# Gated-factor sums on GpSimd, later silus and w2 sums, and another order of loads in the feed-forward part of a hybrid decoder layer

## The edit

Pair 0's four sums of gated blocks move from DVE to GpSimd, and its store waits for those. Pair 0's silu of C11 gets a place of its own (`silu0`), so that it no longer waits for the last store of the factors. The silu of C22 moves from step P7 to P3 and that of C12 from P3 to P4. The w2 sums of step 11 are made and stored in pass w = 1 instead of w = 0. In the w2 stage loads of eight chunks instead of four are issued ahead of the last store of pair 1, the residual is read back in eight DMAs of a tile instead of two of four, at other places, and the samples' product in P1 of the second half stands behind the main products of each chunk, except the last chunk.

```diff
+GATED = [4, 8]
...
+        silu0 = tensor(ffn, "silu0", [P, PAIR_N[0]])
...
+        def silu_place(p, part):
+            if p == 0 and part == C11:
+                return silu0[:]
+            return sil[p][:, part, :]
...
+        def pieces_at(s, w):
+            first = 2 * w - (2 if isinstance(s, int) and s == LEAD + 5 else 0)
+            return [k for k in (first, first + 1) if 0 <= k < pieces_of(s)]
...
             def store_gated(s, p):
-                sp.wait_ge(gat_dve[p], s * 8 + (8 - 8 * LEAD * p))
+                if p == 0:
+                    sp.wait_ge(s_og, s * 4 + 5)
+                else:
+                    sp.wait_ge(gat_dve[p], s * 8 + (8 - 8 * LEAD * p))
...
-                    for k in range(2 * w, min(pieces, 2 * w + 2)):
+                    for k in pieces_at(s, w):
                         store_piece(s, k)
-                    for k in range(2 * w + 2, min(pieces, 2 * w + 4)):
-                        load_piece(s, k)
+                    for k in pieces_at(s, w):
+                        if k + 2 < pieces:
+                            load_piece(s, k + 2)
...
-            for v in range(AHEAD):
+            for e in range(2):
+                sp.wait_ge(pc_st[e], 8 * N_PIECE)
+            for v in range(AHEAD + RAWS):
                 load_chunk(v)
             store_gated(N_SEQ - 1, 1)
-            for e in range(2):
-                sp.wait_ge(pc_st[e], 8 * N_PIECE)
             sp.wait_ge(xp_st, 48)
+            sp.wait_ge(prod_pe[1], 14 * GROUPS)
...
-            for v in range(AHEAD, N_CHUNK):
+            for v in range(AHEAD + RAWS, N_CHUNK):
                 load_chunk(v)
-                if v == 5:
-                    sp.wait_ge(prod_pe[1], 14 * GROUPS)
-                    sp.dma_start(x2[:, 0], xd[0:4].rearrange("t p d -> p t d")).then_inc(x2_ld[0], 16)
-                if v == 9:
+                if 8 <= v < 12:
+                    load_x2(0, (2, 3, 0, 1)[v - 8])
+                if v == 15:
...
+            c11, c12, c21, c22 = (sil[0][:, e, :] for e in range(4))
+            s1, s2, s4 = (gsum[0][:, e, :] for e in range(3))
+            for g in range(GROUPS):
+                if g:
+                    pool.wait_ge(g_st[0], 16 * g)
+                pool.wait_ge(gat_dve[0], 4 * g + 3)
+                nc.gpsimd.tensor_tensor(s1, c12, c22, ALU.add).then_inc(s_og, 1)
+                pool.wait_ge(s_og, 4 * g + 2)
+                nc.gpsimd.tensor_tensor(s2, s1, c11, ALU.subtract).then_inc(s_og, 1)
+                nc.gpsimd.tensor_tensor(c12, c11, c12, ALU.subtract).then_inc(s_og, 1)
+                pool.wait_ge(s_og, 4 * g + 4)
+                pool.wait_ge(gat_dve[0], 4 * g + 4)
+                nc.gpsimd.tensor_tensor(s4, c21, s2, ALU.subtract).then_inc(s_og, 1)
...
                 elif b == P7:
...
                     nc.scalar.activation(bank_of(p, BANK_G), bank_of(p, BANK_E), ACT.Copy).then_inc(seed_g[p], 1)
-                    if w == 0:
-                        act.wait_ge(c22_dve[p], m + 1)
-                        silu(p, C22, post[p][:, 0, :])
                 elif w == 0 and b == P2:
                     act.wait_ge(prod_pe[p], done)
-                    some(g_st[p], g * (48 if p else 16))
+                    some(*((g_st[1], g * 48) if p else (gat_dve[0], g * 4 - 3)))
                     silu(p, C11, bank_of(p, BANK_A))
                 elif w == 0 and b == P3:
+                    act.wait_ge(c22_dve[p], m + 1)
+                    if p == 0:
+                        some(g_st[0], g * 16)
+                    silu(p, C22, post[p][:, 0, :])
+                elif w == 0 and b == P4:
                     act.wait_ge(c12_dve[p], m + 1)
                     silu(p, C12, post[p][:, 1, :])
-                elif w == 0 and b == P4:
                     act.wait_ge(prod_pe[p], done)
                     silu(p, C21, bank_of(p, BANK_G))
...
                         if w == 1 and b in (P3, P4):
-                            for p in pairs:
-                                gated_sums(s, b, p)
-                        if b in (P5, P2) and 2 * w + (b == P2) < pieces_of(s):
-                            piece_sums(s, 2 * w + (b == P2))
+                            if 1 in pairs:
+                                gated_sums(s, b, 1)
+                        if b in (P5, P2) and pieces_at(s, w):
+                            piece_sums(s, pieces_at(s, w)[int(b == P2)])
...
-                    if h == 1 and b in (P1, P2, P3, P8):
-                        if c == 0 and b == P1:
-                            pe.wait_ge(fl_dve, 17)
-                            pe.wait_ge(y_dve, y_count(0, P4, 0))
+                    if h == 1 and (b in (P2, P3, P8) or (b, c) == (P1, CHUNKS - 1)):
...
                             last = y_chunk(q, c, i)
+                    if h == 1 and b == P1 and c < CHUNKS - 1:
+                        if c == 0:
+                            pe.wait_ge(fl_dve, 17)
+                            pe.wait_ge(y_dve, y_count(0, P4, 0))
+                        last = s_chunk(q, c)
```

## The program it belongs to

```python
def swiglu(h, w1, w3, w2):
    return (jax.nn.silu(h @ w1) * (h @ w3)) @ w2
...
        x = x + m
        x = x + swiglu(rmsnorm(x, norm_ffn[l]), w1[l], w3[l], w2[l])
...
    return rmsnorm(x, norm_final), ...
```

## The kernel as it stood

| what | value |
|---|---|
| median time of 3 runs | 1337.74 us (1332.05 to 1339.27) |
| time of the profiled execution, and its span | 1336.73 us, 1334.9 us |
| PE, DVE, ACT, POOL (GpSimd) busy | 1286.3, 874.7, 655.8, 62.1 us |
| mean granted PE clock, as a share of full | 0.988 |
| PE waiting for ACT's copy that seeds bank G (L1494) | 10.6 us in 6 waits, 8.4 of it between 597 and 720 us |
| PE of the samples' product (L2450) waiting for DVE's addition to x (L2383) | 3.0 us, once |
| feed-forward steps, then the w2 stage | about 590 to 1083 us, then to the end |

### Profiler output for the unedited kernel

How to read it: one execution, slowest core, us unless ns; L and a number is a source line. 1 busy time by engine, 2 the same in 40 slices (tenths; PEclk the granted TensorE clock), 3 DMA queues, 4 the chain that set the end, 5 groups by cost and what they waited for, 6 DMA issues and landing times.

```text
span 1334.9 us, 23349 instructions
## 1 busy us (share of the span) xinstructions
PE 1286.3 (96%) x9336; PEld 1170.1 (88%) x9336; DVE 874.7 (66%) x1279; ACT 655.8 (49%) x1000; POOL 62.1 (5%) x105
## 2 busy tenths in 40 slices
PE   7999999999999999999899999999899989999997
PEld 6997899898887888999889999999899977778885
DVE  5333675756225776689888667675788847786666
ACT  5224545632226556457665443333355536565445
POOL 0000321000000320000000000000000000000000
PEclk9999999999999999999999999999899999999999
DMA  5622210534212115225333565546543469998865
GB/s 192 158 72 91 95 33 33 175 121 133 94 68 95 66 63 182 94 85 211 105 120 121 187 231 199 183 155 218 183 155 125 160 227 354 345 308 293 273 209 196
DMA packets 105406, 213.76 MB, mean 160 GB/s; under 512 B 12224, under 2 KB 69856, under 8 KB 96352
## 3 DMA queue, kind: packets, MB, share of 16 engines
q1 hardware_dynamic: 105312, 212.45, 46.6%
HBM read 167.27 MB, written 44.89 MB: 159 GB/s over the span
## 4 chain that ended last, share of the span: by engine, by line
PE 75%; DVE 9%; DMA 8%; ACT 4%; issue 3%; SPq 1%; DVEq 0%; ACTq 0%
PE ps L2443 22%; PE ps L2445 22%; PE ps L2444 21%; DMA x_res<-gated_factors 5%; DVE slots_a L2362 1%; DMA gated_factors<-factors 1%; ACT slots_a L1579 1%; PE ps L2797 1%; PE ps L2793 1%; PE ps L2680 1%; PE ps L2780 1%; PE ps L2450 1%; PE ps L2451 1%; DVE slots_b L2362 1%; PE ps L2770 1%
## 5 line engine op out<-in xcount | busy, mean ns | idle before, releaser
L2443 PE MATMUL ps<-f_hi,wb_b 128*128 128x256 f32 (+1 forms) x528 | 153.3, 290 | 10.6 <-ACT ps L1494 10.6
L2443 PE MATMUL ps<-f_hi,wb_a 128*128 128x256 f32 (+1 forms) x528 | 154.7, 293 | 5.9 <-DVE x_res L2254 3.4
L2443 PE MATMUL ps<-h_hi,whi 128*128 128x320 f32 (+2 forms) x464 | 155.1, 334 | 0.5 <-DVE h_lo L1718 0.5
L2445 PE MATMUL ps<-f_hi,wb_a 128*128 128x256 f32 (+1 forms) x528 | 154.5, 293 | 0.0
L2444 PE MATMUL ps<-f_lo,wb_a 128*128 128x256 f32 (+1 forms) x528 | 154.3, 292 | 0.0
L2445 PE MATMUL ps<-f_hi,wb_b 128*128 128x256 f32 (+1 forms) x528 | 153.3, 290 | 0.0
L2444 PE MATMUL ps<-f_lo,wb_b 128*128 128x256 f32 (+1 forms) x528 | 153.0, 290 | 0.0
L2444 PE MATMUL ps<-h_lo,whi 128*128 128x320 f32 (+2 forms) x464 | 152.7, 329 | 0.0
L2445 PE MATMUL ps<-h_hi,wlo 128*128 128x320 f32 (+2 forms) x464 | 152.6, 329 | 0.0
L2443 PEld LDWEIGHTS ps<-f_hi,wb_b 128*128 128x128 f32 x528 | 100.4, 190 | 12.0 <-issue 6.8
L2443 PEld LDWEIGHTS ps<-f_hi,wb_a 128*128 128x128 f32 x528 | 102.0, 193 | 6.5 <-DVE wb_a L1784 3.6
(11 more groups left out here) (406 smaller groups left out, 3152.9 us busy)
## 6 DMA issues: line engine op xcount, KB each, us to landing
x_res<-in_wstream_g SPq DMA_DIRECT2D x40, 512.0 KB, 4.8
raw<-in_wstream_a SPq DMA_DIRECT2D x19, 1024.0 KB, 4.8
raw<-in_wstream_f SPq DMA_DIRECT2D x17, 1024.0 KB, 7.1
x_res<-in_wstream_f SPq DMA_DIRECT2D x17, 1024.0 KB, 4.8
raw<-in_wstream_b SPq DMA_DIRECT2D x16, 1024.0 KB, 4.9
w_sums<-x_res SPq DMA_DIRECT2D x22, 512.0 KB, 3.2
gated_factors<-factors SPq DMA_DIRECT2D x11, 896.0 KB, 4.8
x_res<-w_sums SPq DMA_DIRECT2D x19, 512.0 KB, 3.9
```

The lines of the kernel that those rows point to most:

```text
L2443: nc.tensor.matmul(out, a_hi, b_hi, start=first, stop=False, skip_group_check=goes_on)
L2445: return nc.tensor.matmul(out, a_lo, b_hi, start=False, stop=last, skip_group_check=goes_on)
```

## On the chip

Faster: a run takes 1.5% less time than it did.

Median 1316.20 us (1314.44 to 1317.55, 4 runs) against 1335.91 us of the kernel before (4 runs): ratio 0.9853, 95% interval 0.982 to 0.9885. The forecast was 1316 us.

The account below looks back on a forecast made before the run. TensorE was taken to set the time, busy for 1286 of 1335 us, so only its idle stretches and lower clock could be won back. Terms of 8 + 7 + 5 + 2 = 22 us gave about 1316 us, range 1304 to 1331.

Parts of the forecast that it names:

- Steps 1 to 5, silus, private place and GpSimd: In steps 1 to 5, ACT's late copy seeding bank G comes earlier, winning 8 of 12 us of PE idling and lower clock.
- No term is added to PE: Over the whole kernel, the change was counted as adding no time to PE's work.
- GpSimd takes about 0.7 us for each sum: Pair 0's sums on GpSimd: estimated from 1.75 us for three times the elements; the store starts some 1 to 2 us later.
- Step 11, later w2 sums: In step 11, PE's 5.6 us idle and 2.8 us lower clock come from DVE's early w2 sums; moving them wins 7 us.
- Start of the w2 stage: 5.5 us idle and 3.4 us lower clock behind a late chunk load; issued earlier, 5 of 9 us won, DMA engines being full.
- The samples' product: In the w2 stage, of PE's 3.0 us idle before the samples' product, 2 us are won.
- The way to the other side: In all 11 groups, GpSimd's sums delay pair 0's store, holding C22's silu and bank G's seed 2 to 3 us; about 1347 us; slower 0.04.

## Looking back

### Why the prediction was right, and which of its terms were not

The main cause of the gain, its largest single part, is the order of the DMA queue where the w2 stage begins (the last stage, in which 90 chunks of w2 and of gated factors are loaded and multiplied). The time fell by 20 us, from 1335.91 to 1316.20 us (ratio 0.9853, interval 0.982 to 0.9885). Of the 21.4 us between the two profiled executions 14.7 us lie between the last gated block of pair 1 (the second half of the tokens; pair 0 is the first) and the end (250.8 to 236.1 us). With only four chunk loads instead of eight put ahead of the last store, this stage took 244.0 us, 7.9 us more, and the kernel 1323.47 us, 7.3 us more. Before, the loads of chunks 4 to 7 stood behind a store that waited for pair 1's last sums, and ACT idled for 11.45 us until chunk 4 had landed; after, it found the chunk there. The total of the forecast, 22 us and 1316 us, was right in its size by luck, since its errors cancel: it added 8 + 7 + 5 + 2 us, the runs give about 4.8, 2, 7.3 and 3.3 us, and about 3 us for a part that had no term.

- *Steps 1 to 5, silus, private place and GpSimd: 8 us.* Measured 4.8 us: with these parts put back the kernel took 1321.03 us. Only 2.3 us of that lie in steps 1 to 10 of the profiled executions (334.3 against 332.0 us); 1.8 us lie in steps 11 to 16, where the later silus help pair 1, which the forecast did not count. The step that failed is "No term is added to PE" for the sums on GpSimd. With the sums on DVE and the new silus kept the kernel took 1311.74 us, so the silus alone are worth 9.3 us (1321.03 less 1311.74) and the move to GpSimd took 4.5 us of that back (3.1 us by the ratios to the kernel before). The forecast let the store start 1 to 2 us later and asked only who reads what it stores. In steps 0 to 4 the store was issued 1.9 to 4.8 us after C21, the last gated block, against about 0.97 us with the sums on DVE, and the load of the next weights stands behind it in the queue; in one step the chain that ended last runs through it. PE's waits between 590 and 720 us hardly fell: for ACT's copies they were 8.4 and 2.5 us before, 7.0 and 3.0 us after.
- *GpSimd takes about 0.7 us for each sum.* In steps 6 to 10 they took 0.74 to 0.92 us in the mean, but in the first steps, where DVE is busy for about nine tenths of the time, 1.1 to 1.4 us in the mean and up to 1.84 us. DVE's own operations were stretched in turn: in step 4 it was spared 1.7 us of sums, and four other operations took 1.84 us longer.

```profile
L984 POOL TENSOR_TENSOR factors<-factors 128x256 f32<-128x256 f32 x6 | 8.3, 1386 | 0.0
L981 POOL TENSOR_TENSOR factors<-factors 128x256 f32<-128x256 f32 x6 | 7.0, 1163 | 183.5 <-DVE factors L2309 183.5
L983 POOL TENSOR_TENSOR factors<-factors 128x256 f32<-128x256 f32 x6 | 6.9, 1153 | 0.5
L987 POOL TENSOR_TENSOR factors<-factors 128x256 f32<-128x256 f32 x6 | 6.5, 1091 | 0.5
```

Those are GpSimd's groups of the changed kernel from 590 to 760 us (count, busy us, mean ns, idle before).

- *Step 11, later w2 sums: 7 us.* Measured about 2 us, by one profiled execution of each (steps 11 to 16 took 145.5 us before, and 143.4 us with the later w2 sums and the silus as before). The forecast put all of the 5.6 us of idle PE down to the w2 sums. PE's waits from 720 to 1000 us show two waits in it; before:

```profile
PE ps L2443 <- DVE x_res L2254: 3.4, 1, 3.4
PE ps L2443 <- ACT ps L1494: 2.2, 1, 2.2
```

After:

```profile
PE ps L2484 <- ACT ps L1532: 3.2, 2, 2.7
```

Only the 3.4 us were the sums' doing. The other is ACT's seed behind pair 1's silu of C11, which waits for the last of pair 1's own three stores; ACT idles 3.60 us for it after, and idled 3.59 us before. The change gave pair 0 a private place for that silu, not pair 1.

- *Start of the w2 stage: 5 of 9 us, because the DMA engines are full there.* The mechanism was right and the discount was wrong. Before, the engines were full from 1090 us on (share 1.02), but moved nothing from 1080 to 1085 us (share 0.00). With the loads ahead of the store they were used to 0.64 of their time from 1070 to 1080 us, with four of them put back behind it to 0.14: the work moved into a gap, and the full stretch afterwards (share 1.02) cost PE 0.15 us of 20. The order of the loads is worth 7.3 us (medians) to 7.9 us (profiled executions).
- *The cut of the residual's load into tiles* had no term. With one load for each half at the same place the kernel took 1319.31 us, so it is worth about 3 us, though the runs of the two kernels overlap: PE then waited 4.1 us for chunks behind the long load, instead of 1.5 us.
- *The samples' product: 2 us.* Measured 3.3 us by the medians (1319.52 us with it put back; the runs overlap), where PE waited 3.9 us for DVE's last addition of the first half.
- *The way to the other side, a silu of C22 held by the delayed store,* did not come. ACT's waits from 597 to 940 us name none for pair 0's stores any more (before, 3.2 us); the runs show two other ways for what GpSimd's sums cost, DVE's longer operations, which took back what DVE was spared, and a later store with a weights' load behind it; how the cost divides between them stays open.

### What to carry to other kernels

A DMA queue that works in program order makes every load behind a store wait for what that store waits for: put loads whose buffers are free ahead of a store whose data come late, and look for DMA engines unused right before they are full. Before giving a busy engine's operations to GpSimd, count what the remaining operations become while both run, and who waits for the result: here DVE was spared 1.7 us and lost 1.84 us in the step that was read, and the store behind the sums was issued 0.9 to 3.9 us later. Split an idle stretch into its waits, one by one, before a change is credited with the whole of it.

### What the runs showed of the hardware that was not expected

- DVE's additions and subtractions of two SBUF tiles were stretched while GpSimd added and subtracted SBUF tiles: 128x512 from 0.69 to 1.22 us, 128x1152 from 1.35 to 1.89 us; and GpSimd's sums rose from 0.74 to as much as 1.84 us. Not every one gave way: a subtraction of 128x1024 at 697.80 us kept its 1.22 us, and GpSimd's sum that began 0.2 us after it took 1.59 us. The gating product with one operand in PSUM took 0.41 us both ways. The Trainium skill, in "SBUF — State Buffer", section "Who interferes with whom", says that a DVE instruction with two SBUF inputs contends with a GpSimd instruction that reads SBUF, and that one with at most one SBUF input does not, outside DVE's 2-port perf modes; the trace agrees with both.
- PE's clock fell after a long wait, but the length of one wait does not tell by itself: 5.5 us of idle where chunk 4 was late, 4.3 us of it in one wait, came with a clock of 0.83 over 20 us (3.4 us more, 0.17 x 20), and from 1095 to 1100 us it was 0.50, the lower of its two levels (1.2 GHz). A single wait of 3.0 us (before, 1150 to 1200 us) and five of at most 1.7 us, 4.1 us in all (each half of the residual in one load), left it at 1.00, while three waits of at most 2.6 us came with 0.91 from 680 to 720 us of the changed kernel.
- The queue's stop is one of issue: before, nothing was issued from 1072.8 to 1085.05 us, and the DMA engines ran empty (share 0.00 from 1080 to 1085 us, 0.87 from 1085 to 1090 us). The Trainium skill, in "DMA: Bandwidth & Descriptors", section "Anatomy of one DMA — SWDGE (gpsimd) path", says that DMA engines do not wait on semaphores and that any wait happens on the issuing sequencer before dispatch. The section is on DMAs that GpSimd issues; the rows of SyncE's queue here agree, with 12.3 us of waiting ahead of the store.
